# Ten convolved projection tiles: 256-column products replaced by 512-column products and an addition

**Profile.** How to read it: one execution, slowest core, us unless ns; L and a number is a source line. 1 busy time by engine, 2 the same in 40 slices (tenths; PEclk the granted TensorE clock), 3 DMA queues, 4 the chain that set the end, 5 groups by cost and what they waited for, 6 DMA issues and landing times.

```text
span 1180.6 us, 18270 instructions
## 1 busy us (share of the span) xinstructions
PE 1167.8 (99%) x6666; PEld 1025.1 (87%) x6666; DVE 899.5 (76%) x1290; ACT 659.1 (56%) x873; POOL 0.2 (0%) x4
## 2 busy tenths in 40 slices
PE   9999999999999999999999999999999999999996
PEld 9889998898888988888888888888888888888885
DVE  5885998987966677777777776777777777777777
ACT  6645665566645567455555545455554555454455
POOL 0000000000000000000000000000000000000000
PEclk9999999999999999999999999999999999999998
DMA  9867746543666546585757566575757566575751
GB/s 341 253 151 196 187 117 170 149 129 108 216 212 180 193 129 176 179 214 178 214 178 203 177 192 188 166 211 178 213 178 206 178 192 189 164 207 178 214 178 71
DMA packets 303483, 217.00 MB, mean 184 GB/s; under 512 B 11366, under 2 KB 264526, under 8 KB 302798
## 3 DMA queue, kind: packets, MB, share of 16 engines
q1 hardware_dynamic: 303262, 216.31, 62.7%
q10 hardware_dynamic: 176, 0.07, 0.0%
HBM read 214.27 MB, written 2.10 MB: 183 GB/s over the span
## 4 chain that ended last, share of the span: by engine, by line
PE 92%; DVE 5%; issue 1%; ACT 1%; DMA 0%; ACTq 0%; DVEq 0%
PE bank L1451 32%; PE bank L1457 17%; PE bank L1423 10%; PE bank L1424 10%; PE bank L1425 10%; PE bank L1604 2%; PE bank L1426 2%; PE bank L1427 2%; PE bank L1428 2%; DVE lo L819 1%; PE bank L1542 1%; PE bank L1573 1%; DVE arena L1045 1%; PE bank L1496 1%; PE bank L1480 1%
## 5 line engine op out<-in xcount | busy, mean ns | idle before, releaser
L819 DVE TENSOR_TENSOR lo<-raw,hi 128x2048 fp32r<-128x2048 f32 x195 | 446.1, 2289 | 112.5 <-ACT hi L392 104.4
L392 ACT CAST hi<-raw 128x2048 fp32r<-128x2048 f32 x194 | 369.8, 1912 | 97.4 <-PE bank L1425 95.6
L1451 PE MATMUL bank<-ux,hi 128*128 128x512 f32 x1696 | 406.2, 391 | 0.0
L1451 PEld LDWEIGHTS bank<-ux,hi 128*128 128x128 f32 x1696 | 312.3, 188 | 61.3 <-DVE arena L1350 0.2
L1457 PEld LDWEIGHTS bank<-ux,lo 128*128 128x128 f32 x1696 | 217.2, 191 | 8.9 <-issue 1.0
L1457 PE MATMUL bank<-ux,lo 128*128 128x256 f32 x1696 | 221.2, 283 | 0.0
L1423 PE MATMUL bank<-hi,ch 128*128 128x512 f32 x462 | 180.7, 391 | 0.0
L1424 PE MATMUL bank<-lo,ch 128*128 128x512 f32 x462 | 179.5, 389 | 0.0
L1425 PE MATMUL bank<-hi,cl 128*128 128x512 f32 x462 | 179.4, 388 | 0.0
L775 ACT COPY arena<-bank 128x256 f32<-128x256 f32 x88 | 32.8, 372 | 195.3 <-PE bank L1457 195.2
L1329 DVE SCALAR_TENSOR_TENSOR arena<-arena,vecs 128x255 f32<-128x255 f32 (+1 forms) x176 | 85.2, 484 | 24.4 <-DVE arena L1329 3.6
(11 more groups left out here) (270 smaller groups left out, 1017.3 us busy)
## 6 DMA issues: line engine op xcount, KB each, us to landing
raw<-in_ffn_w_up_dram SPq DMA_DIRECT2D x88, 1024.0 KB, 5.8
raw<-in_ffn_w_down_dram SPq DMA_DIRECT2D x44, 1024.0 KB, 5.1
raw<-in_w_in_dram SPq DMA_DIRECT2D x28, 1024.0 KB, 5.6
raw<-in_w_out_dram SPq DMA_DIRECT2D x16, 1024.0 KB, 5.1
raw<-in_cross_wkv_dram SPq DMA_DIRECT2D x7, 1024.0 KB, 9.9
arena<-in_x_dram SPq DMA_DIRECT2D x4, 1024.0 KB, 8.5
raw<-in_cross_wq_dram SPq DMA_DIRECT2D x4, 1024.0 KB, 5.5
raw<-in_cross_wo_dram SPq DMA_DIRECT2D x4, 1024.0 KB, 5.0
```

The costliest lines, as they stand in the source:

```text
L392: a.mark(act.copy(hi[:, n % RING, :], raw[:, n % RING, :]), S("hi_ready"))
L819: d.mark(dve.tensor_tensor(lo[:, n % RING, :], raw[:, n % RING, :], hi[:, n % RING, :].bitcast(F32), ALU.subtract), S("lo_ready"))
L1451: pe.matmul(bank[b][:, :], hi[:, s, k * P:(k + 1) * P], ux[:, k, :, :].rearrange("p a b -> p (a b)"), start=(k == 0), stop=False)
```

**Starting point.**

| what | before |
|---|---|
| time, median of 3 runs | 1180.83 us (1180.81 to 1181.35) |
| profiled execution, its own time | 1182.56 us |
| span of the profile | 1180.6 us |
| TensorE (PE) busy | 1167.8 us, 99% |
| VectorE (DVE) busy | 899.5 us, 76% |
| ScalarE (ACT) busy | 659.1 us, 56% |
| mean granted TensorE clock | 0.997 of full speed |
| 99.6 to 205 us: PE, DVE, ACT busy | 104.86, 90.75, 66.44 of 105.40 us |

**Reference program.**

```python
proj = rmsnorm(h, norm_mix) @ w_in            # (256, 2048) @ (2048, 3404)
z, xbc, dt_raw = split(p_ssm)                 # xbc: 1280 columns
xbc = silu(causal_dwconv(xbc, conv_w, conv_b))
xs, b_in, c_in = split(xbc)                   # 768, 256, 256
cb = einsum('bcign,bcjgn->bcijg', cc, bc)     # products of C and B
def causal_dwconv(x, w, b):
    xp = pad(x, 3 in front)
    return sum(xp[:, k:k + seq] * w[k] for k in range(4)) + b
```

**Change tried.** ScalarE's copy takes the second half of the bank. VectorE adds the second half, weighted, into the first tap, and the first half onto the copy, before the three shifted taps. TensorE takes `wide_product` for these tiles, and waits for VectorE's sum of tile n - 3 in place of ScalarE's copy.

```diff
-                a.mark(act.copy(convraw[:, n % RING, :], bank[n % 3][:, 0:T]), S("tile_taken"))
+                a.mark(act.copy(convraw[:, n % RING, :], bank[n % 3][:, T:2 * T]), S("low_taken"))
...
             def conv_rest(n):
 
                 c = n - N_XBC
-                dve.wait_ge(S("tile_taken").sem, TAKEN_XBC + c + 1)
+                dve.wait_ge(S("low_taken").sem, summed(n))
                 s = n % RING
+                go(dve.scalar_tensor_tensor(out=convacc[:, s, :], in0=bank[n % 3][:, T:2 * T], scalar=vecs[:, V_CW + 30 + c:V_CW + 31 + c],
+                                            in1=convacc[:, s, :], op0=ALU.mult, op1=ALU.add))
+                go(dve.tensor_tensor(convraw[:, s, :], bank[n % 3][:, 0:T], convraw[:, s, :], ALU.add), S("tile_summed"))
                 for k in (1, 2, 3):
...
             def w_in_tile(n, mid=None):
-                if N_KRDT <= n - 3 < N_QKV:
-                    pe.wait_ge(S("tile_taken").sem, TAKEN_XBC + n - 3 - N_KRDT)
+                if n - 3 == N_KRDT:
+                    pe.wait_ge(S("tile_taken").sem, TAKEN_XBC)
                 else:
                     pe.wait_ge(S("tile_summed").sem, summed(n - 3))
-                if n < N_QKV:
-                    ready(n)
-                    tile_product(n, n % 3, mid=mid)
-                else:
-                    wide_product(n, n % 3, mid=mid)
+                wide_product(n, n % 3, mid=mid)
```

More of the change, by code:

```diff
@@ L2004 @@
 TAKEN_XBC = 1
-TAKEN_U = TAKEN_XBC + 10
+TAKEN_U = TAKEN_XBC
 N_SSD = 27
@@ L2010, in summed @@
 def summed(n):
-    return n - N_CQ + 1 - (11 if n > N_KRDT else 0) - (4 if n >= N_ZB else 0)
+    return n - N_CQ + 1 - (n > N_KRDT) - (4 if n >= N_ZB else 0)
 def z_bank(n):
```

**After the run.** The kernel now needs 0.83% more time.

The changed kernel takes 1190.63 us (median of 4 runs, 1190.16 to 1192.15) against 1180.82 us; the ratio is 1.0083, 95% interval 1.0071 to 1.0095. It is slower by 9.8 us.

A forecast was written before the change was run, and what follows sets the result against it. The prediction took TensorE, never still, to bound the stage, with VectorE's chain close to making it wait. 1180.8 us plus 8.0 us of delay plus 0.9 us of lost clock gave 1189.7 us, 8 in 10 between 1186.8 and 1192.6 us.

The forecast's parts named there:

- VectorE as the limit in this stage, with 1.7 us of slack: From 106 us to the tenth convolved tile VectorE idles only twice, 0.84 and 0.87 us, for ScalarE's split.
- 0.97 us a tile and 8.0 us of delay at the tenth SiLU: VectorE's added multiply-add and addition cost 9.7 us for ten tiles; less idle time, the tenth tile's taps end 8.0 us later.
- TensorE's gain of 1.6 us: Wide products in place of narrow ones save TensorE about 1.6 us over ten tiles, swallowed by its wait before tile 26.
- The lost clock: TensorE, idle over 9 us ahead of the B and C products, may lose its granted clock: 0 to 3 us, 0.9 added.
- Hardly a later wait to take it up: After the B and C products TensorE, busy 99% of the span, hardly waits again, so the end moves by 8.0 us.
- The other side: VectorE's additions run in hidden gaps, B and C products are not delayed: 1179.2 us; faster by over 0.2% had chance 0.05.

**Why the prediction was right.**

The main cause of the 9.8 us: VectorE's two additions a tile lengthen, by 9.7 us less 1.7 us of idle time, the one chain of work that ends in the SiLU of the tenth convolved tile, and TensorE, which multiplies the B and C tiles ahead of tile 26, has to wait 9.5 us for that SiLU. With the wide products but without the additions the kernel took 1180.5 us (1181.2 us before); with the narrow products and two additions of that size it took 1190.4 us. The late SiLU makes about 8.1 us of the loss, and the clock that TensorE loses in the wait about 1.4 us.

Point by point:

- VectorE as the limit in this stage, with 1.7 us of slack: right. Before, it had waited three times up to 170 us, 7.6 us in all, 5.9 us of it ahead of its work on the first convolved tile. In the changed kernel only the 5.9 us are left.
- 0.97 us a tile and 8.0 us of delay at the tenth SiLU: right. The instructions start 0.51 and 0.46 us apart, and the first product of B and C starts 8.13 us later, counted from the start of the stage.
- TensorE's gain of 1.6 us, swallowed by the wait: right in the main. The durations used for it, 5.74 us for a narrow tile and 5.59 us for a wide one, give 1.5 us for ten tiles, and 1.5 us it was: in the changed kernel TensorE is through with tile 25 at 64.4 us from the start of the stage in place of 65.9 us, and then waits. With the wide products but without the additions TensorE was ready 1.9 us sooner, and the B and C products began 0.75 us sooner, as VectorE then waited that much less for ScalarE's split; the time, 0.9994 of that before (0.9985 to 1.0003), cannot be told from it.
- The lost clock, put at 0.9 us out of a range of 0 to 3 us: the mechanism was right, the term was too small, and the choice of 0.9 us was worked out from no row. The granted clock went to 0.50 during the wait and was at full again only behind 179 us; the B and C products and the first 16 products of tile 26 took 2.5 us longer. With the wait filled by spare products the clock stayed at 1.00 and the kernel took 1189.35 us, 1.3 us less than the changed kernel without them. The Trainium skill, "TensorE: Matmul & The Clock Gate", section "What's actually happening", says that the clock has two levels, 1.2 GHz when idle and 2.4 GHz when busy; the trace agrees: the granted clock was 0.50 in the wait and 1.00 ahead of it, and the B and C products, which take 1.31 us at the upper level, took 2.56 us at the lower.
- "Hardly a later wait to take it up": not quite. TensorE had waited for VectorE's segments ahead of tile 28; coming 10.6 us later there, it found them ready, and 1.1 us came back. This is why 2.5 us of lost clock cost about 1.4 us net.
- The other side, that only the 1.6 us remain because the additions run in gaps: VectorE's rows had no further gaps, and the SiLU came 8.13 us later.

The sum was 1189.7 us; the median was 1190.63 us, 0.9 us above it, of which about 0.5 us is the clock (1.4 us net against 0.9 us). The rest is within the scatter of the runs, 2 us. That the clock's term misses by no more than 0.5 us is in part luck: the 2.5 us that the clock cost and the 1.1 us that a later wait gave back were not sized, and they pull against each other.

**What to carry to other kernels.**

Work that is moved from an engine that is busy 99% of the time to one that is busy 76% is not moved to a free engine: look at the stretch, not at the share over the span. Here VectorE had 1.7 us of idle time in about 60 us between its first and its last work on these ten tiles, so 8.1 of the 9.7 us added there came out as delay, while the engine that was relieved could hardly use its gain because the same chain set its next wait. When an engine is late as a whole, moving the consumer's first wait only moves the stall: with the B and C products one tile later one wait of 9.5 us became three of 8.1 us, and the time stayed.

**What the runs showed of the hardware.**

- A wait can cost TensorE more than its length: behind a wait of 9.5 us the granted clock was 0.50 for about 5 us of work, which took 2.5 us longer. With the B and C products one tile later, in the one execution that was profiled, 16 products behind a wait of 2.7 us took 5.11 us in place of 3.74 us, and behind one of 3.9 us the granted clock was 0.50 to 0.68 from 190 to 196 us and a tile took 2.4 us longer; behind one of 1.5 us, in the same execution, the clock stayed at 1.00.
- A VectorE instruction of 128x256 costs the same whether one of its operands comes from a PSUM bank, where TensorE writes its products, or all come from the arena, the kernel's workspace in SBUF: the multiply-add 0.48 us either way, the addition 0.42 us (changed kernel) and 0.43 us (narrow products with two additions on the arena alone).
